# Computing the next pass's normalised, transposed input inside the current pass's output projection

## The chip, the cores and the metric

One Trainium2 chip, eight NeuronCores, one launch. The metric is device time in microseconds of the slowest core, from the first to the last instruction. Every core runs the same program. Cores 0 to 3 and 4 to 7 compute the four prompt sequences (each sequence on two cores), and each core has 16 of the 128 sample rows.

## The reference, cut to what matters

Two layers. Each reads x (2048 tokens by 2048 columns per prompt sequence, plus the sample rows) and computes

```
h = rmsnorm(x, norm_g)            # x * rsqrt(mean(x*x) + eps) * g
p = h @ w_in                      # 2048 -> 6160 columns, split in 14 parts
o_a = gated linear attention(...) # each branch 512 wide, times its SiLU gate
o_b = spatial gating(...)
o_c = short convolution(...)
o_d = S5 state space scan + GLU(...)
x = x + concat(o_a, o_b, o_c, o_d) @ w_out
```

A last rmsnorm gives the output. The change is about the first and the last line: the norm of x that feeds `w_in`, and the product with `w_out` with its residual addition.

## The kernel before

**Staging.** `build_program` runs four passes in the order (layer 0, half 0), (0, 1), (1, 0), (1, 1). A half is 1024 prompt tokens in 8 tiles of 128 rows; half 1 has a ninth tile with the 16 sample rows. Ahead of each layer `layer_params` (L355) loads and derives its constants. `final_norm` (L1066) ends the program. Each pass is one call of `layer_pass(l, h)` (L503).

**Phase 0** (L512 to L537) makes hT, the normalised input in bf16, transposed so that columns lie on partitions. Per tile of 128 rows: SP loads 128x2048 f32 into one of two xt buffers (L520); ACT squares it with a row sum (L521), takes the square root (L524); DVE takes the reciprocal (L527); ACT scales x into xn in bf16 (L529); PE transposes xn in 16 blocks, four to a PSUM bank, through banks 6 and 7 (L350 in `transpose_to`); DVE multiplies each group of four by the norm weights into hT (L534). The tiles are issued one after the other. With two xt and two xn buffers the load of a tile can run while the tile ahead of it is worked on.

**The middle** (L543 to L786) is the input projections (L322, L338) and the four branches, which write mT, 16 blocks by 1040 tokens.

**The output projection** (L790 to L807). The outer loop runs over 8 column blocks of 256 (`cb_`), the inner one over the 8 or 9 token tiles. For each of the 64 or 72 steps: SP loads the 128x256 f32 piece of x into one of six buffers xo (L799), PE runs 16 matmuls of 128x256 into one of six PSUM banks (L802), DVE adds the two (L805), SP stores the sum (L807). POOL loads the weights of a block, 128x16x256, into one of two buffers (L293 in `load_w`); it waits until the matmuls that read the buffer's old content have ended.

**What sets the order.** `Prog` writes one instruction list per engine, in the order of the Python calls, and each instruction has its semaphore waits just ahead of it in that same list (L122 to L136). Nothing is reordered later. All loads and stores of the output projection and of phase 0 are on SP's list:

```
799: P.dma("xo%d" % b, xo[b][0:rows, :], ..., w=["xo%d" % b])
...
807: P.dma("xs%d" % b, ..., xo[b][0:rows, :], r=["xo%d" % b], w=["xscratch"])
```

So SP holds load n, store n, load n+1, store n+1, and store n waits for addition n. `P.barrier()` makes the next instruction of each engine except POOL wait for all that was issued before it. PE's matmul n of the output projection waits, by its PSUM bank, for addition n-6.

**Ticks.** `tick()` (L259) advances a generator that is held in `TICK[0]` to its next `yield`; the S5 scan uses it to put its steps between projection matmuls. At the output projection it is empty in the kernel before.

Of the kernel before, what the change touches and what calls it, by code (L numbers as in the profile page):

```python
# [7 lines left out]
BF16 = mybir.dt.bfloat16  # L8
# [3 lines left out]
D = 2048  # L12
PT = 6160
NS = 16
# [7 lines left out]
DUMP = None  # L22
# [139 lines left out]
def build_program():  # L162
    nc = bass.Bass("TRN2", target_bir_lowering=False)
    P = Prog(nc)

    def din(name, shape):
        return nc.dram_tensor(name, list(shape), F32, kind="ExternalInput").ap()
# [4 lines left out]
    xp = din("xp", [2048, D]); xs = din("xs", [NS, D])  # L172
# [19 lines left out]
    x1 = nc.dram_tensor("x1s", [2048 + NS, D], F32, kind="Internal").ap()  # L192
    x2 = nc.dram_tensor("x2s", [2048 + NS, D], F32, kind="Internal").ap()
# [63 lines left out]
    TICK = [None]  # L257

    def tick():  # L259
        gen = TICK[0]  # L260
        if gen is not None:
            try:
                next(gen)
            except StopIteration:
                TICK[0] = None

    CV = Carver()
# [6 lines left out]
    def bc(ap, shape):  # L274
        return ap.to_broadcast(list(shape))
# [20 lines left out]

    def token_blocks(NT):
        out = []
        t = 0
        while t < NT:  # L300
            n = min(512, NT - t)
            out.append((t, n))
            t += n
        return out
# [3 lines left out]
    def next_ps(lo=0, hi=6):  # L308
        i = lo + psrr["i"] % (hi - lo)
        psrr["i"] += 1  # L310
        return psb[i], "ps%d" % i

    def proj_fm(l, c0, ncols, NT, evac, rows=128):
        for b0 in range(0, ncols, 256):
            nb = min(256, ncols - b0)
            wv, wk = load_w(w_in[l, :, c0 + b0:c0 + b0 + nb])
            for f0 in range(0, nb, 128):
                m = min(128, nb - f0)
                for (t0, n) in token_blocks(NT):
                    pt, pk = next_ps()  # L320
                    for k in range(16):
                        P.pe(lambda e, k=k, pt=pt, wv=wv, f0=f0, m=m, t0=t0, n=n: e.matmul(  # L322
                            pt[0:m, 0:n], lhsT=wv[:, k, f0:f0 + m], rhs=hT[:, k, t0:t0 + n],
                            start=(k == 0), stop=(k == 15)), r=[wk, "hT"], w=[pk])
                    evac((b0 + f0) // 128, t0, n, pt[0:m, 0:n], pk)
                    tick()
# [17 lines left out]
    def transpose_to(dst_fn, src_ap, rows, ncol_tiles, dt, skey, evac):  # L344
        pt, pk = next_ps(6, 8)
        idn = identb if dt == BF16 else ident
        pv = pt[:].bitcast(BF16)[:, 0:ncol_tiles * 128] if dt == BF16 else pt[:, 0:ncol_tiles * 128]
        pv = pv.rearrange("p (a b) -> p a b", a=ncol_tiles)
        for j in range(ncol_tiles):
            P.pe(lambda e, j=j, pv=pv: e.transpose(pv[:, j, 0:rows], src_ap[0:rows, j * 128:(j + 1) * 128],  # L350
                                                   idn[0:rows, 0:rows]),
                 r=[skey, "ident", "identb"], w=[pk])
        evac(pv[:, :, 0:rows], pk)
# [146 lines left out]
            dbg_dump("BL", BL[:], ["BL"]); dbg_dump("CL", CL[:], ["CL"])  # L500
            dbg_dump("cr", cr_, ["cr"]); dbg_dump("ci", ci_, ["ci"]); dbg_dump("BBr", BBr, ["BBr"]); dbg_dump("CMr", CMr, ["CMr"])

    def layer_pass(l, h):  # L503
        NT = 1024 + (NS if h == 1 else 0)
        tiles = [(i * 128, 128) for i in range(8)] + ([(1024, NS)] if h == 1 else [])
        xin = (xp, xs) if l == 0 else (x1[0:2048, :], x1[2048:2048 + NS, :])
        xout = (x1[0:2048, :], x1[2048:2048 + NS, :]) if l == 0 else (x2[0:2048, :], x2[2048:2048 + NS, :])

        def xrows(pair, ti, rows):
            return pair[0][h * 1024 + ti * 128:h * 1024 + ti * 128 + rows, :] if rows == 128 else pair[1]  # L510

        P.barrier()  # L512
        CV.reset()
        xt = [CV.get([128, D]) for _ in range(2)]
        xn = [CV.get([128, D], BF16) for _ in range(2)]
        junk = CV.get([128, D], BF16)
        ssq = CV.get([128, 20])
        for ti, (t0, rows) in enumerate(tiles):
            b = ti % 2
            P.dma("xl%d" % b, xt[b][0:rows, :], xrows(xin, ti, rows), w=["xt%d" % b])  # L520
            P.act(lambda e, b=b, rows=rows, ti=ti: e.activation(out=junk[0:rows, :], in_=xt[b][0:rows, :], func=AF.Square,  # L521
                                                                accum_out=ssq[0:rows, ti:ti + 1]),
                  r=["xt%d" % b], w=["junk", "ssq%d" % ti])
            P.act(lambda e, rows=rows, ti=ti: e.activation(out=ssq[0:rows, ti:ti + 1], in_=ssq[0:rows, ti:ti + 1], func=AF.Sqrt,  # L524
                                                           scale=1.0 / D, bias=epsb[0:rows, :]),
                  r=["ssq%d" % ti, "epsb"], w=["ssq%d" % ti])
            P.dve(lambda e, rows=rows, ti=ti: e.reciprocal(out=ssq[0:rows, ti:ti + 1], in_=ssq[0:rows, ti:ti + 1]),  # L527
                  r=["ssq%d" % ti], w=["ssq%d" % ti])
            P.act(lambda e, b=b, rows=rows, ti=ti: e.activation(out=xn[b][0:rows, :], in_=xt[b][0:rows, :], func=AF.Copy,  # L529
                                                                scale=ssq[0:rows, ti:ti + 1]),  # L530
                  r=["xt%d" % b, "ssq%d" % ti], w=["xn%d" % b])
            for k4 in range(4):
                def ev(pv, pk, k4=k4, t0=t0, rows=rows):
                    P.dve(lambda e: e.tensor_tensor(out=hT[:, 4 * k4:4 * k4 + 4, t0:t0 + rows], in0=pv,  # L534
                                                    in1=bc(ng[:, l, 4 * k4:4 * k4 + 4].unsqueeze(2), [128, 4, rows]), op=ALU.mult),
                          r=[pk, "ng"], w=["hT"])
                transpose_to(None, xn[b][:, k4 * 512:(k4 + 1) * 512], rows, 4, BF16, "xn%d" % b, ev)  # L537

        if (SUB if h == 1 else STAGE) < 2:
            return  # L540
# [7 lines left out]
        def ev_q(ft, t0, n, pv, pk):  # L548
            P.act(lambda e: e.activation(out=qT[:, ft, t0:t0 + n], in_=pv, func=AF.Copy), r=[pk], w=["qT"])
        proj_fm(l, SEG["q"], 256, NT, ev_q)  # L550

# [236 lines left out]
        if (SUB if h == 1 else STAGE) < 6:  # L788
            return
        P.barrier()  # L790
        CV.reset()
        xo = [CV.get([128, 256]) for _ in range(6)]
        cnt = 0
        for cb_ in range(8):
            wv, wk = load_w(w_out[l, :, cb_ * 256:(cb_ + 1) * 256])
            for ti, (t0, rows) in enumerate(tiles):
                b = cnt % 6
                cnt += 1
                P.dma("xo%d" % b, xo[b][0:rows, :], xrows(xin, ti, rows)[:, cb_ * 256:(cb_ + 1) * 256], w=["xo%d" % b])  # L799
                pt, pk = next_ps()  # L800
                for k in range(16):
                    P.pe(lambda e, k=k, pt=pt, wv=wv, t0=t0, rows=rows: e.matmul(pt[0:rows, 0:256], lhsT=mT[:, k, t0:t0 + rows],  # L802
                                                                                rhs=wv[:, k, :], start=(k == 0), stop=(k == 15)),
                         r=[wk, "mT", "mT3"], w=[pk])
                P.dve(lambda e, b=b, pt=pt, rows=rows: e.tensor_tensor(out=xo[b][0:rows, :], in0=pt[0:rows, 0:256], in1=xo[b][0:rows, :],  # L805
                                                                      op=ALU.add), r=[pk, "xo%d" % b], w=["xo%d" % b])
                P.dma("xs%d" % b, xrows(xout, ti, rows)[:, cb_ * 256:(cb_ + 1) * 256], xo[b][0:rows, :], r=["xo%d" % b], w=["xscratch"])  # L807

    def gla_samples(l, qT, kT, vtok, alrT, gla_out):
        g = CV.get  # L810
# [289 lines left out]
    def dump():  # L1100
        dh = nc.dram_tensor("dbg_h", [128, 16 * 1040], BF16, kind="ExternalOutput").ap()
        dm = nc.dram_tensor("dbg_m", [128, 16 * 1040], BF16, kind="ExternalOutput").ap()
        P.barrier()
        P.dma("st", dh, hT[:].rearrange("p a b -> p (a b)"), r=["hT"])
        P.dma("st", dm, mT[:].rearrange("p a b -> p (a b)"), r=["mT", "mT3"])
        P.barrier()

    if STAGE >= 99:
        for l in range(2):
            layer_params(l)  # L1110
            for h in range(2):
                layer_pass(l, h)
                if DUMP == (l, h):
                    dump()
        final_norm()
    else:
        layer_params(0)
        if STAGE >= 1:
            layer_pass(0, 0)
        if STAGE >= 7:  # L1120
            layer_pass(0, 1)
        if STAGE >= 8:
            final_norm()
# [45 lines left out]
```

How the kernel before makes its waits and increments, by code:

```python
            def run(phys, eng, last=False):  # L120
                have = {}
                for fn, waits, q, inc in self.ops[phys]:
                    for s, v in waits.items():
                        if have.get(s, 0) < v:
                            eng.wait_ge(sems[s], v)
                            have[s] = v
                    if DEBUG_EMIT:
                        try:
                            fn(eng).then_inc(sems[q], inc)
                        except Exception as ex:
                            msg = str(ex)[:300]
                            if msg not in ERRS:
                                ERRS[msg] = (phys, q)
                                print("EMIT-ERR", phys, q, msg, flush=True)
                        continue
                    fn(eng).then_inc(sems[q], inc)
                if last:
                    for q, v in final.items():
                        eng.wait_ge(sems[q], v)
```

## Time and profile before

| | us |
|---|---|
| median of 2 runs | 7025.67 (6991.74 to 7059.6) |
| profiled execution, its own time | 7068.86 |
| span of its slowest core (core 3), the one shown | 7067.3 |
| spans of the eight cores | 6943.1 to 7067.3 |
| mean granted TensorE clock, cores 0 to 3 / 4 to 7 | 0.691 / 0.706 |

Times in the rows below are microseconds from the start of core 3's span unless they are marked ns. Each timeline row gives start, duration, engine, line, operation, output and input, count, and in brackets how long the engine was idle before it and what ended that. SPq rows are issues of DMAs, not their transfers. The granted clock is a share of full speed.

### The profile page before, as it was taken

The page shows a single profiled execution, that of the slowest core. Times are in us where ns is not written, and L with a number is a line of the kernel's source. Part 1 is how long each engine was busy: PE and PEld are TensorE (multiplying, and loading weights), DVE is VectorE, ACT ScalarE, POOL GpSimd, SP SyncE. Part 2 cuts the span into 40 slices and gives each one's busy share as a digit, 9 for nine tenths or more (in the row PEclk, how much of TensorE's full clock was granted, in tenths as well). Part 3 has the DMA queues.
Part 4 walks back from the last instruction along what each step waited for, and adds up shares of the span by engine and source line. Part 5 has one row for each costly group of instructions (what it writes and reads, how often), then busy time and mean ns, then how long its engine had stood idle before and what let it go on. Part 6 is the DMA issues. An engine that isn't in the chain of part 4 may idle for free.

```text
span 7067.3 us, 56056 instructions; the slowest of 8 cores (6943.1 to 7067.3 us)
## 1 busy us (share of the span) xinstructions
PE 3037.6 (43%) x17848; PEld 1765.4 (25%) x17848; DVE 2546.2 (36%) x5767; ACT 920.3 (13%) x1668; POOL 154.2 (2%) x138
## 2 busy tenths in 40 slices
PE   0635333563726333645216533337553533245530
PEld 0312221242413122323113212214322311222420
DVE  2134555401042665320041255562012266552011
ACT  0231011001221111100022211100022110110001
POOL 0000000000000000000000000000000000000000
PEclk9857666776757666768656666667875766567875
DMA  2312101244302001233313110104440200014334
GB/s 25 72 12 30 18 10 15 36 85 106 37 14 36 12 12 13 30 37 77 60 53 36 24 17 8 18 12 70 90 87 12 50 12 12 1 25 39 78 95 158
DMA packets 420790, 289.23 MB, mean 41 GB/s; under 512 B 69810, under 2 KB 409300, under 8 KB 411988
## 3 DMA queue, kind: packets, MB, share of 16 engines
q0 software_dynamic: 273504, 135.54, 15.4%
q1 hardware_dynamic: 146996, 150.11, 7.8%
q8 instruction: 148, 2.42, 0.2%
q14 instruction: 142, 1.16, 0.1%
HBM read 365.17 MB, written 55.94 MB: 60 GB/s over the span
## 4 chain that ended last, share of the span: by engine, by line
PE 32%; DVE 24%; DMA 19%; issue 14%; ACT 8%; SPq 2%; DVEq 1%; ACTq 0%; POOLq 0%; POOL 0%
PE psb L322 20%; DMA sb_arena<-xp 6%; DMA sb_arena<-x1s 6%; PE psb L338 4%; DVE sb_arena L924 2%; DVE sb_arena L922 2%; DVE psb L921 2%; DVE psb L972 2%; DMA sb_arena<-x2s 2%; DVE sb_arena L805 2%; DMA sb_wbuf<-w_in 1%; PE psb L802 1%; SPq L91 1%; ACT sb_arena L981 1%; DVE psb L969 1%
## 5 line engine op out<-in xcount | busy, mean ns | idle before, releaser
L322 PE MATMUL psb<-sb_hT,sb_wbuf 128*128 128x512 bf16 (+2 forms) x6560 | 1444.3, 384 | 33.0 <-ACT sb_Sbf L675 10.6
L802 PE MATMUL psb<-sb_wbuf,sb_mT 128*128 128x256 bf16 (+1 forms) x4352 | 660.2, 319 | 495.9 <-DVE sb_arena L805 448.2
L322 PEld LDWEIGHTS psb<-sb_hT,sb_wbuf 128*128 128x128 bf16 (+1 forms) x6560 | 613.6, 108 | 821.6 <-issue 510.8
L987 PE MATMUL psb<-sb_arena,sb_CL 128*128 128x128 bf16 x512 | 128.6, 301 | 1430.5 <-ACT sb_arena L980 821.2
L802 PEld LDWEIGHTS psb<-sb_wbuf,sb_mT 128*128 128x128 bf16 (+1 forms) x4352 | 472.5, 112 | 684.2 <-issue 571.1
L805 DVE TENSOR_TENSOR sb_arena<-psb,sb_arena 128x256 f32<-128x256 f32 (+1 forms) x272 | 115.2, 424 | 1105.2 <-DMA sb_arena<-xp 477.2
L987 PEld LDWEIGHTS psb<-sb_arena,sb_CL 128*128 128x128 bf16 x512 | 64.9, 127 | 1453.4 <-issue 1453.4
L921 DVE TENSOR_TENSOR psb<-psb,sb_TC 128x512 f32<-128x512 f32 x256 | 178.4, 697 | 474.5 <-ACT sb_arena L692 268.0
L338 PE MATMUL psb<-sb_wbuf,sb_hT 128*128 128x256 bf16 (+1 forms) x2176 | 326.2, 326 | 31.5 <-DMA sb_wbuf<-w_in 31.5
L350 PE MATMUL psb<-sb_identb,sb_arena 128*128 128x128 bf16 (+1 forms) x744 | 102.7, 295 | 476.5 <-DVE sb_arena L587 167.1
L980 ACT ACTIVATE sb_arena<-sb_arena 128x512 bf16<-128x512 f32 x128 | 80.6, 630 | 1600.9 <-DVE sb_arena L925 1600.9
L338 PEld LDWEIGHTS psb<-sb_wbuf,sb_hT 128*128 128x128 bf16 (+1 forms) x2176 | 252.4, 117 | 99.1 <-issue 34.1
L622 DVE SCALAR_TENSOR_TENSOR sb_arena<-sb_arena 128x256 bf16<-128x256 f32 x32 | 13.6, 425 | 639.6 <-ACT sb_arena L620 639.6
L969 DVE TENSOR_TENSOR_SCAN psb<-sb_MAG,sb_Xc,sb_arena 128x128 f32<-128x128 f32 x512 | 239.8, 468 | 0.2
L972 DVE TENSOR_TENSOR_SCAN psb<-sb_MAG,sb_Xc,sb_arena 128x128 f32<-128x128 f32 x512 | 237.7, 464 | 0.4
L91 POOL DMA_DIRECT2D sb_wbuf<-w_in x100 | 114.2, 1142 | 5261.7 <-PE psb L322 2240.3
L350 PEld LDWEIGHTS psb<-sb_identb,sb_arena 128*128 128x128 bf16 (+1 forms) x744 | 64.3, 127 | 516.4 <-issue 516.4
L521 ACT ACTIVATE sb_arena<-sb_arena 128x2048 bf16<-128x2048 f32 (+1 forms) x34 | 64.5, 1896 | 916.0 <-DMA sb_arena<-xp 466.0
L923 DVE TENSOR_TENSOR psb<-psb,sb_TC 128x512 f32<-128x512 f32 x256 | 176.5, 689 | 0.0
L922 DVE TENSOR_TENSOR sb_arena<-psb,sb_TS 128x512 f32<-128x512 f32 x256 | 174.1, 680 | 0.1
L924 DVE TENSOR_TENSOR sb_arena<-psb,sb_TS 128x512 f32<-128x512 f32 x256 | 173.9, 679 | 0.0
L925 DVE TENSOR_TENSOR sb_arena<-psb,sb_arena 128x512 f32<-128x512 f32 x256 | 173.7, 679 | 0.0
(237 smaller groups left out, 3219.4 us busy)
## 6 DMA issues: line engine op xcount, KB each, us to landing
sb_wbuf<-w_in POOLq DMA_DIRECT2D x96, 1024.0 KB, 9.3
sb_wbuf<-w_out POOLq DMA_DIRECT2D x32, 1024.0 KB, 10.8
sb_arena<-x1s SPq DMA_DIRECT2D x129, 128.0 KB, 2.8
sb_arena<-xp SPq DMA_DIRECT2D x16, 1024.0 KB, 4.8
sb_arena<-xp SPq DMA_DIRECT2D x128, 128.0 KB, 2.9
x1s<-sb_arena SPq DMA_DIRECT2D x128, 128.0 KB, 2.2
sb_arena<-x1s SPq DMA_DIRECT2D x16, 1024.0 KB, 5.9
x2s<-sb_arena SPq DMA_DIRECT2D x128, 128.0 KB, 1.8
```

The source lines that it names most:

```text
L91: self._rec(phys, q, lambda e: e.dma_start(out=out, in_=in_, **kw), r, w, 16)
L322: P.pe(lambda e, k=k, pt=pt, wv=wv, f0=f0, m=m, t0=t0, n=n: e.matmul(pt[0:m, 0:n], lhsT=wv[:, k, f0:f0 + m], rhs=hT[:, k, t0:t0 + n], star ...
L338: P.pe(lambda e, k=k, pt=pt, wv=wv, b0=b0, nb=nb, t0=t0, rows=rows: e.matmul(pt[0:rows, b0:b0 + nb], lhsT=hT[:, k, t0:t0 + rows], rhs=wv[: ...
L802: P.pe(lambda e, k=k, pt=pt, wv=wv, t0=t0, rows=rows: e.matmul(pt[0:rows, 0:256], lhsT=mT[:, k, t0:t0 + rows], rhs=wv[:, k, :], start=(k = ...
L805: P.dve(lambda e, b=b, pt=pt, rows=rows: e.tensor_tensor(out=xo[b][0:rows, :], in0=pt[0:rows, 0:256], in1=xo[b][0:rows, :], op=ALU.add), r ...
L921: P.dve(lambda e: e.tensor_tensor(out=a1p, in0=src_r, in1=tc, op=ALU.mult), r=keys_r + ["TC"], w=[ak])
L922: P.dve(lambda e: e.tensor_tensor(out=a2, in0=src_i, in1=ts, op=ALU.mult), r=keys_r + ["TS"], w=["a2"])
L923: P.dve(lambda e: e.tensor_tensor(out=a3p, in0=src_i, in1=tc, op=ALU.mult), r=keys_r + ["TC"], w=[bk])
L924: P.dve(lambda e: e.tensor_tensor(out=a4, in0=src_r, in1=ts, op=ALU.mult), r=keys_r + ["TS"], w=["a4"])
L969: P.dve(lambda e, j=j, gp=gp: e.tensor_tensor_scan(out=Wr[:, j, :], data0=bc(MAG[:, gp:gp + 1], [128, 128]), data1=Er[:, j, :], initial=Xc ...
L972: P.dve(lambda e, j=j, gp=gp: e.tensor_tensor_scan(out=Wi[:, j, :], data0=bc(MAG[:, gp:gp + 1], [128, 128]), data1=Ei[:, j, :], initial=Xc ...
L987: P.pe(lambda e, pt=pt, gp=gp, j=j: e.matmul(pt[:, 0:128], lhsT=CL[:, gp, 0, :], rhs=Xr[:, j, :], start=(j == 0), stop=False), r=["CL", "X ...
```

## The change

Phase 0 becomes a generator, `phase0_gen(l, h, base)`, that yields after each tile and takes its buffers from the arena at `base`. Pass (0, 0) still runs it at its start. In the three passes that have a successor, the output projection puts the successor's generator into `TICK[0]`, with its buffers behind the six xo buffers, and calls `tick()` after every eighth step; what is left runs after the last step. The successor then skips its own phase 0 and the barrier ahead of it. `layer_params(1)` now comes after phase 0 of pass (1, 0).

```diff
-    def layer_pass(l, h):
-        NT = 1024 + (NS if h == 1 else 0)
+    def phase0_gen(l, h, base):
         tiles = [(i * 128, 128) for i in range(8)] + ([(1024, NS)] if h == 1 else [])
         xin = (xp, xs) if l == 0 else (x1[0:2048, :], x1[2048:2048 + NS, :])
...
-        P.barrier()
-        CV.reset()
-        xt = [CV.get([128, D]) for _ in range(2)]
-        xn = [CV.get([128, D], BF16) for _ in range(2)]
-        junk = CV.get([128, D], BF16)
-        ssq = CV.get([128, 20])
+        cv = Carver()
+        cv.reset(base, base + 30 * 1024)
+        xt = [cv.get([128, D]) for _ in range(2)]
+        xn = [cv.get([128, D], BF16) for _ in range(2)]
+        junk = cv.get([128, D], BF16)
+        ssq = cv.get([128, 20])
         for ti, (t0, rows) in enumerate(tiles):
...
                 transpose_to(None, xn[b][:, k4 * 512:(k4 + 1) * 512], rows, 4, BF16, "xn%d" % b, ev)
+            yield
+
+    def layer_pass(l, h, p0done=False, nxt=None):
...
+        if not p0done:
+            P.barrier()
+            for _ in phase0_gen(l, h, 0):
+                pass
...
         P.barrier()
-        CV.reset()
+        CV.reset(0, 8 * 1024)
         xo = [CV.get([128, 256]) for _ in range(6)]
         cnt = 0
+        if nxt is not None:
+            TICK[0] = phase0_gen(nxt[0], nxt[1], 8 * 1024)
         for cb_ in range(8):
...
                 P.dma("xs%d" % b, xrows(xout, ti, rows)[:, cb_ * 256:(cb_ + 1) * 256], xo[b][0:rows, :], r=["xo%d" % b], w=["xscratch"])
+                if cnt % 8 == 0:
+                    tick()
+        while TICK[0] is not None:
+            tick()
...
-        for l in range(2):
-            layer_params(l)
-            for h in range(2):
-                layer_pass(l, h)
+        order = [(0, 0), (0, 1), (1, 0), (1, 1)]
+        for i_, (l, h) in enumerate(order):
+            if h == 0:
+                layer_params(l)
+            layer_pass(l, h, p0done=(i_ > 0), nxt=(order[i_ + 1] if i_ + 1 < len(order) else None))
```

## Rows read from the trace of the kernel before

**Rows 1.** The page: the engines' busy time.
```profile
PE 3037.6 (43%) x17848; PEld 1765.4 (25%) x17848; DVE 2546.2 (36%) x5767; ACT 920.3 (13%) x1668; POOL 154.2 (2%) x138
```

**Rows 2.** Busy time by window: the output projection of pass (0, 0). PE, PEld, DVE, ACT, POOL, granted clock, DMA share, GB/s.
```profile
1416.00:1709.00 293.00, 162.46 (x1009) 114.32 (x1007) 27.15 (x64) 0.00 (x0) 9.13 (x8) 0.75 0.44 86
```

**Rows 3.** The page's groups: the addition of the output projection, all four passes.
```profile
L805 DVE TENSOR_TENSOR sb_arena<-psb,sb_arena 128x256 f32<-128x256 f32 (+1 forms) x272 | 115.2, 424 | 1105.2 <-DMA sb_arena<-xp 477.2
```

**Rows 4.** Timeline of all engines in the middle of the output projection of pass (0, 0).
```profile
1500.44 0.42 DVE L805 TENSOR_TENSOR sb_arena<-psb,sb_arena 128x256 f32<-128x256 f32 x1 [3.42 <-DMA sb_arena<-xp]
...
1501.28 1.14 POOL L91 DMA_DIRECT2D sb_wbuf<-w_out  x1 [37.54 <-PE psb L802]
1501.42 0.38 SPq L91 DMA_DIRECT2D sb_arena<-xp  x1
1504.75 0.42 DVE L805 TENSOR_TENSOR sb_arena<-psb,sb_arena 128x256 f32<-128x256 f32 x1 [3.88 <-DMA sb_arena<-xp]
...
1505.32 1.91 PE L802 MATMUL psb<-sb_wbuf,sb_mT 128*128 128x256 bf16 x16 [1.94 <-DVE sb_arena L805]
...
1512.46 0.42 DVE L805 TENSOR_TENSOR sb_arena<-psb,sb_arena 128x256 f32<-128x256 f32 x1 [7.29 <-DMA sb_arena<-xp]
```

**Rows 5.** Timeline of PE there: the matmuls that begin at 1513.03.
```profile
1513.03 3.57 PE L802 MATMUL psb<-sb_wbuf,sb_mT 128*128 128x256 bf16 x16 [5.81 <-DVE sb_arena L805]
```

**Rows 6.** Timeline from the last addition of pass (0, 0) into phase 0 of (0, 1).
```profile
1708.55 0.42 DVE L805 TENSOR_TENSOR sb_arena<-psb,sb_arena 128x256 f32<-128x256 f32 x1 [3.54 <-DMA sb_arena<-xp]
...
1717.05 1.91 ACT L521 ACTIVATE sb_arena<-sb_arena 128x2048 bf16<-128x2048 f32 x1 [357.17 <-DMA sb_arena<-xp]
...
1719.13 1.28 ACT L524 ACT_TABLE_LOAD   x1
```

**Rows 7.** Timeline of one tile in the middle of that phase 0.
```profile
1729.11 2.00 ACT L529 ACTIVATE sb_arena<-sb_arena 128x2048 bf16<-128x2048 f32 x1 [3.27 <-DVE sb_arena L527]
1731.01 1.89 ACT L521 ACTIVATE sb_arena<-sb_arena 128x2048 bf16<-128x2048 f32 x1
...
1731.25 1.01 PE L350 MATMUL psb<-sb_identb,sb_arena 128*128 128x128 bf16 x8 [3.30 <-ACT sb_arena L529]
...
1733.09 0.29 ACT L524 ACTIVATE sb_arena<-sb_arena,sb_epsb 128x1 f32<-128x1 f32 x1
...
1733.64 0.58 PE L350 MATMUL psb<-sb_identb,sb_arena 128*128 128x128 bf16 x4 [0.28 <-DVE sb_hT L534]
...
1734.53 0.69 DVE L534 TENSOR_TENSOR sb_hT<-psb,sb_ng 128x512 bf16<-128x512 bf16 x1 [0.17 <-DVE sb_hT L534]
```

**Rows 8.** Timeline of pass (1, 0): the end of the parameters, and its first tile's root and scaling.
```profile
3639.38 0.18 DVE L494 TENSOR_SCALAR sb_CL<-sb_arena 128x32 bf16<-128x32 f32 x1
...
3647.99 0.29 ACT L524 ACTIVATE sb_arena<-sb_arena,sb_epsb 128x1 f32<-128x1 f32 x1
...
3648.65 2.00 ACT L529 ACTIVATE sb_arena<-sb_arena 128x2048 bf16<-128x2048 f32 x1 [0.36 <-DVE sb_arena L527]
```

**Rows 9.** DMA issues in two phases 0: KB each, median us from issue to landing.
```profile
sb_arena<-xp SPq DMA_DIRECT2D x8, 1024.0 KB, 4.8
...
sb_arena<-x1s SPq DMA_DIRECT2D x8, 1024.0 KB, 5.9
```

**Rows 10.** Timeline where phase 0 of (0, 1) ends: last full tile, sample tile, first projection.
```profile
1772.84 0.69 DVE L534 TENSOR_TENSOR sb_hT<-psb,sb_ng 128x512 bf16<-128x512 bf16 x1 [0.17 <-DVE sb_hT L534]
...
1777.45 0.22 DVE L534 TENSOR_TENSOR sb_hT<-psb,sb_ng 128x64 bf16<-128x64 bf16 x1 [0.17 <-PE psb L350]
...
1778.24 44.32 PE L322 MATMUL psb<-sb_hT,sb_wbuf 128*128 128x512 bf16 x240 [0.97 <-DVE sb_hT L534]
```

**Rows 11.** Timelines: first projection of (1, 0); last addition of (1, 0); first projection of (1, 1).
```profile
3699.64 6.80 PE L322 MATMUL psb<-sb_hT,sb_wbuf 128*128 128x512 bf16 x23 [1.57 <-DVE sb_hT L534]
...
5145.50 0.42 DVE L805 TENSOR_TENSOR sb_arena<-psb,sb_arena 128x256 f32<-128x256 f32 x1 [4.80 <-DMA sb_arena<-x1s]
...
5214.80 10.53 PE L322 MATMUL psb<-sb_hT,sb_wbuf 128*128 128x512 bf16 x55 [0.97 <-DVE sb_hT L534]
```

More of the change, by code:

```diff
@@ L501, in s5_params @@
             dbg_dump("cr", cr_, ["cr"]); dbg_dump("ci", ci_, ["ci"]); dbg_dump("BBr", BBr, ["BBr"]); dbg_dump("CMr", CMr, ["CMr"])
-    def layer_pass(l, h):
-        NT = 1024 + (NS if h == 1 else 0)
+    def phase0_gen(l, h, base):
         tiles = [(i * 128, 128) for i in range(8)] + ([(1024, NS)] if h == 1 else [])
         xin = (xp, xs) if l == 0 else (x1[0:2048, :], x1[2048:2048 + NS, :])
-        xout = (x1[0:2048, :], x1[2048:2048 + NS, :]) if l == 0 else (x2[0:2048, :], x2[2048:2048 + NS, :])
         def xrows(pair, ti, rows):
             return pair[0][h * 1024 + ti * 128:h * 1024 + ti * 128 + rows, :] if rows == 128 else pair[1]
-        P.barrier()
-        CV.reset()
-        xt = [CV.get([128, D]) for _ in range(2)]
-        xn = [CV.get([128, D], BF16) for _ in range(2)]
-        junk = CV.get([128, D], BF16)
-        ssq = CV.get([128, 20])
+        cv = Carver()
[4 more added lines that the diff above has]
+        ssq = cv.get([128, 20])
         for ti, (t0, rows) in enumerate(tiles):
@@ L537, in layer_pass, with xrows @@
                 transpose_to(None, xn[b][:, k4 * 512:(k4 + 1) * 512], rows, 4, BF16, "xn%d" % b, ev)
+            yield
+    def layer_pass(l, h, p0done=False, nxt=None):
+        NT = 1024 + (NS if h == 1 else 0)
+        tiles = [(i * 128, 128) for i in range(8)] + ([(1024, NS)] if h == 1 else [])
+        xin = (xp, xs) if l == 0 else (x1[0:2048, :], x1[2048:2048 + NS, :])
+        xout = (x1[0:2048, :], x1[2048:2048 + NS, :]) if l == 0 else (x2[0:2048, :], x2[2048:2048 + NS, :])
+        def xrows(pair, ti, rows):
+            return pair[0][h * 1024 + ti * 128:h * 1024 + ti * 128 + rows, :] if rows == 128 else pair[1]
+        if not p0done:
+            P.barrier()
+            for _ in phase0_gen(l, h, 0):
+                pass
         if (SUB if h == 1 else STAGE) < 2:
@@ L1108, in build_program @@
     if STAGE >= 99:
-        for l in range(2):
-            layer_params(l)
-            for h in range(2):
-                layer_pass(l, h)
-                if DUMP == (l, h):
-                    dump()
+        order = [(0, 0), (0, 1), (1, 0), (1, 1)]
[3 more added lines that the diff above has]
+            layer_pass(l, h, p0done=(i_ > 0), nxt=(order[i_ + 1] if i_ + 1 < len(order) else None))
+            if DUMP == (l, h):
+                dump()
         final_norm()
```

## The prediction

> **What bounds the kernel now.** I read the page first. No engine is busy for more than 43% of the span [rows 1]. So the stages have limits of their own, and only the two that the change touches matter. For them I used windows, then timelines.
>
> The output projection: in pass (0, 0) it lasts 293 us for 64 steps, 4.6 us each, in which DVE works 27 us and PE 162 us [rows 2]. Over all 272 additions DVE waited 1105.2 us, 4.06 us ahead of each, mostly for the piece of x [rows 3]. The timeline shows the ring: an addition ends at 1500.86, SP issues its store and then the next load at 1501.42, 0.56 us later, and the next addition begins at 1504.75 when that load is there [rows 4]. SP cannot issue load n+1 earlier, as store n stands ahead of it and waits for addition n. The path is add, store issue, load, add. PE is not on it: its 16 matmuls take 1.9 to 3.6 us and then PE waits for an addition to free a bank [rows 4, 5]; it runs up to six steps ahead.
>
> Phase 0: nothing else runs. From the last addition of pass (0, 0), over at 1708.97, to the first projection matmul at 1778.24 are 69.3 us [rows 6, 10]. For (1, 1) it is 5145.92 to 5214.80, 68.9 us [rows 11]. For (1, 0) it begins after the parameters, 3639.56 to 3699.64, 60.1 us [rows 8, 11]. In its middle it is a pipeline over two buffers: ACT's squaring of the next tile begins as the scaling of this one ends [rows 7].
>
> **What it adds.** A tick stands after step 8, 16 and so on. It issues one load of 1 MB (SP), four ACT instructions, the reciprocal and four multiplications (DVE), 16 transposes (PE). All of it is behind step 8k and ahead of step 8k+1 on each list. On SP the 1 MB load stands behind store 8k, which waits for addition 8k. On PE the transposes stand ahead of the matmuls of step 8k+1, and their wait for xn holds back everything behind them. So PE stops after step 8k until the tile is there, and ring and lead drain, and then nothing is left to add: the path runs through the whole tile. Its parts, from the end of addition 8k to the start of addition 8k+1:
>
> - to the issue of the 1 MB load, 0.56 us, as for any load [rows 4];
> - landing: 4.8 us from the input tensor, 5.9 from x1 [rows 9]. 7 of the 22 ticks counted below read the former, 15 the latter; I take 5.3, in the middle;
> - squaring with its sum to the root, 1731.01 to 1733.09, 2.08 [rows 7];
> - root to scaling, 3647.99 to 3648.65, 0.66, taken where DVE has nothing else to do [rows 8];
> - scaling to the first transpose, 1729.11 to 1731.25, 2.14 [rows 7];
> - transposes, 1731.25 to the end of the last group at 1734.22, 2.97; DVE's multiplications overlap them, and the last lies beside the next matmuls [rows 7];
> - the 16 matmuls of step 8k+1: 3.57 us after 5.81 us of idleness, against 1.91 where PE had been working [rows 4, 5]. PE is idle for over 10 us here, so I take 3.57. A matmul of 256 columns in 223 ns is the 1.2 GHz level;
> - to the addition, 0.1, between nothing and the 0.31 us from the last transposes' end at 1734.22 to their multiplication at 1734.53 [rows 7].
>
> Sum 17.4 us, in place of the 4.06 us that an addition waits today: 13.3 us more per tick. Afterwards the ring runs as before at about 4.5 us a step (4.06 of waiting and the addition's 0.42), slower than PE even at 3.57 us, so nothing is caught up and nothing more is lost. The piece of x for step 8k+1 is loaded meanwhile, but store 8k+1 blocks SP from loading more than this one.
>
> How many ticks stand between steps: passes (0, 0) and (1, 0) have 64 steps, so 7, the eighth falling after the last step. Pass (0, 1) has 72 steps and its successor 8 tiles, so all 8. Together 22, and 22 x 13.3 = 293 us. The first squaring of each pass's phase brings a table load of 1.28 us [rows 6]; it now stands in a tick: 3.8 us. Added: 297 us.
>
> **What it removes.** After (0, 0): of the 69.3 us, the last tick and the sample tile stay. 0.56 + 5.3 + 2.08 + 0.66 + 2.14, then 3.97 to the last multiplication (1731.25 to 1735.22), 4.14 for the 16-row tile (1773.53 to 1777.67) and 0.57 to the first matmul [rows 7, 10]: 19.4 us. Gain 49.9. After (1, 0) likewise 68.9 - 19.4 = 49.5. Before (1, 0) all tiles are done, and only the 0.6 us of the barrier remain: 60.1 - 0.6 = 59.5. Removed: 158.9 us.
>
> **At no cost.** The weights: POOL issues a load when PE has left the buffer, at 1501.28 for instance, and the addition that is late by it stands at 1512.46, so a burst lasts some 10 us [rows 4]. PE needs about 20 us for the eight steps after a tick (an estimate: two at 3.57, six at 1.9 to 2.3) and the ring about 36, so the burst is over before the next tick's load. The load of the second w_in block begins some 25 us ahead of the first projection, which itself works on the first block for about half of the 44 us of its 240 matmuls [rows 10]. The bank counter moves by 4 in a tick, but the banks are drained by then. If that cover is gone, see the first rival.
>
> **Sum.** 297 - 159 = +138 us on the profiled execution's 7068.9 us, 2.0%. The profiled execution is 0.6% above the median of 7025.67; scaled to that the change is +138, and the forecast is 7164 us.
>
> Bounds of a tick: with a landing of 4.8 us and matmuls in 1.91 us it is 15.2 us, 11.2 more, net +91. With a landing of 6.0 and a collision with a weight load (below) 22 us, 18 more, net +241.
>
> **A rule beside it.** The Trainium skill, in "TensorE: Matmul & The Clock Gate", section "Architectural detail: the array is 16× 32×32, not 1× 128×128" (and again in "Step-by-step: what each phase is for"), says that PE may pull weight loads ahead of running matmuls, while the matmuls keep program order. By that rule the matmuls of step 8k+1 can't pass the waiting transposes; that is the sum above, and by the opposite it would be the second rival's.
>
> **Rivals.**
>
> 1. The tick's load meets the weights. The addition at 1512.46, whose piece of x was loaded inside a weight burst, waited 7.29 us where the one ahead of it waited 3.88 [rows 4], 3.4 us more. For 1 MB I take 4 us, 22 times: 88 us more, 7252 us. Against it: the timing of the bursts above. For it: that timing rests on how fast PE rebuilds its lead. The Trainium skill ("DMA: Bandwidth & Descriptors", "Queues, rings and completion order") says that each DMA engine serves the queues that have work in turn, a packet at a time; so neither load would go first, and the 3.4 us agree.
>
> 2. The work hides. The place is PE's list: if PE's lead of six steps (about 27 us) covered the 13 us from issue to xn, the ring would only see the 1 MB load ahead of a small one, some 0.4 us of issue and 5.3 - 3.3 = 2.0 us more of landing (3.3 from the load at 1501.42 to its addition [rows 4]). 22 x 2.4 + 3.8 - 158.9 = -102 us, 6924 us; with everything hidden -155 us, 6871. It decides at 158.9 - 3.8 = 155 over 22, 7.0 us per tick: below it the change gains. For it: DVE, ACT and DMA are mostly free in this stage [rows 2]. Against it: the load can't be issued before addition 8k, and by then the lead is used up.
>
> 3. The transposes wake the clock. They run for 3 us ahead of step 8k+1. If its matmuls then ran in 1.91 us, each tick costs 1.7 us less: +101 us, 7127 us. For it: matmuls of a step in an unbroken run of steps took 1.91 us [rows 4]. Against it: the one row after a long idle time has 3.57 for all sixteen [rows 5]. I count it as part of the range.
>
> **Chances.** Forecast with its spread (net +91 to +190) 0.70, of it a little under half above the 2% line; rival 1 0.16; rival 2 0.10, of it 0.04 beyond -2%; the rest for anything else with a small effect. Two per cent, 140 us, is about what a measurement of this kernel tells from no change, and the forecast lies just under it. Faster by more 0.05, within 0.47, slower by more 0.48. The range leaves out rival 2 and takes in rival 1 and the lower bound: 7085 to 7262 us.
>
> **What would show it.** In the changed profile DVE's waits at L805 hold 22 of about 17 us, 13 us above the usual; PE's idle time ahead of L350 in the output projection is ended by ACT's L529; the 1 MB loads are issued about 0.6 us after an addition; the first projection of (0, 1) follows the last addition by about 19 us, that of (1, 0) follows the parameters at once; the output projections of the first three passes grow by about 94 to 108 us and the fourth not at all. Waits of 20 us or more would speak for rival 1, under 7 us for rival 2. The forecast is wrong if ticks are late by less because a transfer lands sooner, or if the ring behind a tick is slower than 4.5 us a step.

## The result and the profile after

The changed kernel takes 7143.36 us (median of 11 runs, 7125.49 to 7227.53), the one before 7016.70 (10 runs beside it, 6989.31 to 7060.95). The measured ratio is 1.0196, with a 95% interval from 1.0156 to 1.0237: slower, by about 2%. The two medians alone are 126.7 us apart, 1.8%. The forecast was 7164 us from a median of 7025.67 (1.0197). The profiled execution took 7170.06 us; its slowest core is core 4, with a span of 7168.5. Some executions of a program on eight cores are slower, with one die at a lower granted clock: all ratios and times below leave those out, except ringspread's row of the stage table, whose profile is of such a run.

The page's groups, changed kernel (the addition of the output projection is now L819, its matmuls L816, ACT's scaling L526):

```profile
L816 PE MATMUL psb<-sb_wbuf,sb_mT 128*128 128x256 bf16 (+1 forms) x4352 | 559.7, 295 | 163.6 <-DVE sb_arena L819 115.6
L350 PE MATMUL psb<-sb_identb,sb_arena 128*128 128x128 bf16 (+1 forms) x744 | 102.7, 294 | 1036.6 <-ACT sb_arena L526 792.5
...
L819 DVE TENSOR_TENSOR sb_arena<-psb,sb_arena 128x256 f32<-128x256 f32 (+1 forms) x272 | 115.3, 424 | 1059.5 <-PE psb L816 369.4
```

L350 is where the change shows: PE sits idle 792.5 us ahead of transposes until ACT has scaled a tile, and 163.6 us ahead of the projection's own matmuls, where it had been 495.9. The addition's row would mislead: its idle time even fell, from 1105.2 us [rows 3] to 1059.5. A tick now splits DVE's wait among the reciprocal, the multiplications and the addition, so one has to measure from addition to addition.

Windows over the four output projections, changed kernel (PE, PEld, DVE, ACT, POOL, granted clock, DMA share, GB/s), the first of which answers to [rows 2]:

```profile
1386.00:1775.00 389.00, 138.66 (x1120) 115.08 (x1118) 47.68 (x99) 31.36 (x29) 9.13 (x8) 0.67 0.39 83
3130.00:3548.00 418.00, 155.65 (x1263) 126.30 (x1261) 53.90 (x112) 35.66 (x33) 6.85 (x6) 0.68 0.32 76
4903.00:5274.00 371.00, 137.37 (x1118) 114.36 (x1115) 47.65 (x99) 31.37 (x29) 9.13 (x8) 0.68 0.39 87
6644.00:6938.00 294.00, 156.70 (x1134) 115.05 (x1132) 30.46 (x72) 0.00 (x0) 6.85 (x6) 0.86 0.37 80
```

Three projections have grown and the fourth, which has no successor, has not. ACT now works in them, yet the DMA share fell: the stage is not fuller, it is longer.

One tick, timeline of all engines, changed kernel:

```profile
1470.59 0.42 DVE L819 TENSOR_TENSOR sb_arena<-psb,sb_arena 128x256 f32<-128x256 f32 x1 [3.92 <-DMA sb_arena<-xp]
...
1471.51 0.94 SPq L91 DMA_DIRECT2D sb_arena<-xp  x2
1476.77 1.91 ACT L518 ACTIVATE sb_arena<-sb_arena 128x2048 bf16<-128x2048 f32 x1 [45.63 <-DMA sb_arena<-xp]
...
1478.87 0.29 ACT L521 ACTIVATE sb_arena<-sb_arena,sb_epsb 128x1 f32<-128x1 f32 x1
...
1479.52 2.00 ACT L526 ACTIVATE sb_arena<-sb_arena 128x2048 bf16<-128x2048 f32 x1 [0.36 <-DVE sb_arena L524]
1481.67 1.01 PE L350 MATMUL psb<-sb_identb,sb_arena 128*128 128x128 bf16 x8 [31.52 <-ACT sb_arena L526]
...
1484.44 16.49 PE L816 MATMUL psb<-sb_wbuf,sb_mT 128*128 128x256 bf16 x128
...
1488.23 0.42 DVE L819 TENSOR_TENSOR sb_arena<-psb,sb_arena 128x256 f32<-128x256 f32 x1 [2.59 <-PE psb L816]
```

From 1471.01 to 1488.23 are 17.22 us. PE had been idle for 31.52 us, since 1450.15. It had ended the matmuls of step 16 some 20 us before the addition of step 16, and its lead could not go on: the next entries of its list were transposes of a tile that had not been loaded.

The clock in the second half of this tick (same columns as above):

```profile
1481.00:1488.00 7.00, 5.53 (x33) 4.03 (x34) 2.77 (x4) 0.52 (x1) 0.00 (x0) 0.50 0.00 0
```

The granted clock is 0.50, the lower of its two levels (1.2 GHz of 2.4), through the transposes and the matmuls behind them.

The two ends of a projection, timeline, changed kernel: the last addition of (0, 0), its last 1 MB load, the first projection of (0, 1); and the end of the parameters ahead of (1, 0).

```profile
1774.23 0.42 DVE L819 TENSOR_TENSOR sb_arena<-psb,sb_arena 128x256 f32<-128x256 f32 x1 [3.48 <-DMA sb_arena<-xp]
...
1775.25 0.33 SPq L91 DMA_DIRECT2D sb_arena<-xp  x1
...
1781.29 1.91 ACT L518 ACTIVATE sb_arena<-sb_arena 128x2048 bf16<-128x2048 f32 x1 [46.23 <-DMA sb_arena<-xp]
...
1794.13 0.22 DVE L531 TENSOR_TENSOR sb_hT<-psb,sb_ng 128x64 bf16<-128x64 bf16 x1 [0.17 <-PE psb L350]
1796.23 15.94 PE L322 MATMUL psb<-sb_hT,sb_wbuf 128*128 128x512 bf16 x79 [2.28 <-issue]
...
3721.70 0.18 DVE L494 TENSOR_SCALAR sb_CL<-sb_arena 128x32 bf16<-128x32 f32 x1
3722.45 12.79 PE L322 MATMUL psb<-sb_hT,sb_wbuf 128*128 128x512 bf16 x45 [14.76 <-DVE sb_CL L494]
```

The stage table below is worked out from such timelines of all eight cores, the median core of each stage. "P" is a projection from the start of its first addition to the end of its last. "S01" and "S23" run from the last addition of (0, 0) and (1, 0) to the next pass's first projection matmul. "S12" is phase 0 of (1, 0) with the barrier behind it, wherever it stands. "Tick" is the mean wait from the end of addition 8k to the start of addition 8k+1 on the slowest core, over the 22 places. The rows below the first two are the experiments.

| kernel | P00 | P01 | P10 | P11 | S01 | S12 | S23 | tick |
|---|---|---|---|---|---|---|---|---|
| before | 295.9 | 308.2 | 282.3 | 297.7 | 69.7 | 60.1 | 70.1 | 3.8 |
| changed | 389.2 | 416.9 | 375.7 | 296.0 | 21.8 | 0.6 | 22.3 | 17.8 |
| late | 294.5 | 308.2 | 280.3 | 294.3 | 67.2 | 58.3 | 67.2 | 3.8 |
| loadearly | 326.4 | 346.3 | 317.3 | 295.3 | 12.6 | 0.6 | 12.6 | 8.8 |
| normearly | 313.4 | 328.0 | 302.3 | 292.9 | 9.2 | 0.6 | 9.3 | 6.6 |
| spread | 314.6 | 327.3 | 305.7 | 294.9 | 2.5 | 0.6 | 2.7 | 4.1 |
| notrans | 327.6 | 345.9 | 319.0 | 293.8 | 20.3 | 0.6 | 20.2 | 9.2 |
| ring | 186.1 | 185.4 | 195.3 | 197.7 | 74.6 | 60.2 | 73.9 | 1.9 |
| ringafter | 282.4 | 314.5 | 299.7 | 194.2 | 28.1 | 0.6 | 30.8 | 25.3 |
| ringspread | 202.5 | 206.2 | 213.6 | 195.4 | 11.2 | 0.6 | 11.4 | 3.0 |

Before to changed: the three projections grew by 93.3 + 108.7 + 93.4 = 295.4 us, the stretches shrank by 47.9 + 59.5 + 47.8 = 155.2. That is +140.2 us; the medians of the runs differ by 126.7. The other stages account for the rest, by a few us each and both ways, among them S5 and projection stages that the change does not touch.

### The profile page after: what moved, and what is told of

Read it like the earlier page. It is cut to its first block, busy times and chain, and to the rows that moved or that the text cites. A ratio compares the mean times of both kernels' runs of the same rounds, so it can differ in the third digit from the quotient of the medians.

```text
span 7168.5 us, 55871 instructions; the slowest of 8 cores (7070.7 to 7168.5 us)
## 1 busy us (share of the span) xinstructions
PE 2908.4 (41%) x17848; PEld 1733.5 (24%) x17848; DVE 2548.9 (36%) x5767; ACT 921.0 (13%) x1667; POOL 154.2 (2%) x138
## 4 chain that ended last, share of the span: by engine, by line
PE 34%; DVE 23%; DMA 18%; issue 13%; ACT 8%; SPq 1%; DVEq 1%; ACTq 0%; POOLq 0%
PE psb L322 19%; DMA sb_arena<-x1s 6%; DMA sb_arena<-xp 5%; PE psb L338 4%; PE psb L816 4%; DVE sb_arena L942 2%; DVE sb_arena L940 2%; DVE psb L939 2%; DMA sb_arena<-x2s 2%; DVE psb L990 2%; DVE sb_arena L819 1%; SPq L91 1%; ACT sb_arena L999 1%; PE psb L350 1%; DVE psb L987 1%
## 5 line engine op out<-in xcount | busy, mean ns | idle before, releaser
L322 PE MATMUL psb<-sb_hT,sb_wbuf 128*128 128x512 bf16 (+2 forms) x6560 | 1425.6, 381 | 50.8 <-DVE sb_CL L494 14.8
L816 PE MATMUL psb<-sb_wbuf,sb_mT 128*128 128x256 bf16 (+1 forms) x4352 | 559.7, 295 | 163.6 <-DVE sb_arena L819 115.6
L350 PE MATMUL psb<-sb_identb,sb_arena 128*128 128x128 bf16 (+1 forms) x744 | 102.7, 294 | 1036.6 <-ACT sb_arena L526 792.5
L816 PEld LDWEIGHTS psb<-sb_wbuf,sb_mT 128*128 128x128 bf16 (+1 forms) x4352 | 450.1, 105 | 270.3 <-issue 186.9
L819 DVE TENSOR_TENSOR sb_arena<-psb,sb_arena 128x256 f32<-128x256 f32 (+1 forms) x272 | 115.3, 424 | 1059.5 <-PE psb L816 369.4
L350 PEld LDWEIGHTS psb<-sb_identb,sb_arena 128*128 128x128 bf16 (+1 forms) x744 | 64.2, 127 | 1076.9 <-issue 1076.9
```

## The experiments

**late: no tick between the steps.** The whole phase runs after the last step.

```diff
-                if cnt % 8 == 0:
-                    tick()
         while TICK[0] is not None:
             tick()
```

> The changed kernel without the tick between the steps: the whole phase 0 of the next pass runs after the last step of the output projection, still without its own barrier. Theory (each tick puts a whole tile's load, norm and transposes on the path of the output projection): the projections fall back to the 296, 308 and 282 us of the kernel before, the stretches around them to about 68, 60 and 68 us, and the time to about 7015 us, as before. Rival (the loss comes from the other buffers, the missing barrier or the clock, not from the place of the ticks): it stays at about 7143 us.

Measured: ratio 0.9957 (0.9911 to 1.0003) to the kernel before. The three projections are back within 2 us of it, the stretches at 67.2, 58.3 and 67.2. So the buffers' new places, the missing barrier and the parameters' order cost nothing; the place of the ticks costs it all. What is left is about 2 us a stretch: in the kernel before, SP issues the first 1 MB load 2.50 us after the last addition, as the barrier waits for the last store to land, and here after 0.50.

**loadearly: only the 1 MB loads one tick earlier.** One load is issued ahead of the first step; each tick issues the next tile's.

```diff
+        load(0)
+        yield
+        for ti in range(n):
+            if ti + 1 < n:
+                load(ti + 1)
+            norm(ti)
+            for k4 in range(4):
+                group(ti, k4)
+            yield
```

> The changed kernel, but each tile's 1 MB load is issued one tick earlier. Theory: the wait of the addition behind a tick falls from 17.7 us to about 9.2, because the landing (5.3) is gone and ACT's squaring and root (2.1 and some) run ahead too, as only the reciprocal stands behind an addition; left are reciprocal and scaling 2.5, transposes 3.0, matmuls 3.6. 22 x (9.2 - 4.1) = 112 us in place of 295, so about 6970 us. Rival 1 (it is the sharing of the DMA engines between the 1 MB loads, the weights and the pieces of x): the same bytes move in the same stage, so within 30 us of 7143.

Measured: two runs of 6925.28 and 6915.14 us, ratio 0.9877 (0.9764 to 0.9989): faster than the kernel before, by an interval that ends just short of no change. The same bytes move in the same stage and the wait behind a tick is half. One tick, timeline (the additions are L838):

```profile
1468.53 0.42 DVE L838 TENSOR_TENSOR sb_arena<-psb,sb_arena 128x256 f32<-128x256 f32 x1 [3.92 <-DMA sb_arena<-xp]
1468.87 0.15 DVE L529 RECIPROCAL sb_arena<-sb_arena 128x1 f32<-128x1 f32 x1
...
1469.12 2.00 ACT L531 ACTIVATE sb_arena<-sb_arena 128x2048 bf16<-128x2048 f32 x1 [34.21 <-DVE sb_arena L529]
...
1471.27 1.01 PE L350 MATMUL psb<-sb_identb,sb_arena 128*128 128x128 bf16 x8 [23.84 <-ACT sb_arena L531]
...
1477.26 0.42 DVE L838 TENSOR_TENSOR sb_arena<-psb,sb_arena 128x256 f32<-128x256 f32 x1 [2.02 <-PE psb L835]
```

The reciprocal follows the addition without a gap: landing, squaring and root were done long before, on lists of their own. ACT waited 34.21 us for an instruction of 0.15 us that stood behind an addition on DVE. The projections grew by 30.5 + 38.1 + 35.0 = 103.6 us; 112 had been expected. The time is below the 6970 us of the expectation because the stretches S01 and S23 also fell, to 12.6 us, which it had not counted.

**normearly: the norm one tick earlier too.**

```diff
+        load(0)
+        load(1)
+        norm(0)
+        yield
+        for ti in range(n):
+            for k4 in range(4):
+                group(ti, k4)
+            if ti + 1 < n:
+                norm(ti + 1)
+            if ti + 2 < n:
+                load(ti + 2)
+            yield
```

> As the run with early loads, but load and norm both lie one tick ahead, so that the scaled tile is ready when PE comes to its transposes. Theory: behind a tick only the alternation of the transposes with DVE's multiplications over two banks is left, about 2.4 us, and the matmuls, 3.6: a wait of about 6.1 us, 2.0 above the usual; 45 us in all, about 6905 us. Rival 1 (contention): within 30 us of 7143. Rival 3 of the prediction (the clock): if PE stays warm the matmuls take 1.9 us, the wait is about 4.4, and it is another 35 us less.

Measured: 6881.74 us, ratio 0.9819 (0.9753 to 0.9886), faster than before. The projections grew by 17.5 + 19.8 + 20.0 = 57 us; 45 had been expected. Timeline of a tick (the additions are L841, the matmuls L838):

```profile
1465.29 0.42 DVE L841 TENSOR_TENSOR sb_arena<-psb,sb_arena 128x256 f32<-128x256 f32 x1 [3.76 <-DMA sb_arena<-xp]
1465.62 0.68 DVE L540 TENSOR_TENSOR sb_hT<-psb,sb_ng 128x512 bf16<-128x512 bf16 x1
...
1466.32 0.83 SPq L91 DMA_DIRECT2D sb_arena<-xp  x2
...
1466.45 0.59 PE L350 MATMUL psb<-sb_identb,sb_arena 128*128 128x128 bf16 x4 [23.84 <-DVE sb_hT L540]
...
1467.69 6.54 PE L838 MATMUL psb<-sb_wbuf,sb_mT 128*128 128x256 bf16 x47
...
1472.07 1.91 ACT L523 ACTIVATE sb_arena<-sb_arena 128x2048 bf16<-128x2048 f32 x1 [0.95 <-DMA sb_arena<-xp]
1472.40 0.42 DVE L841 TENSOR_TENSOR sb_arena<-psb,sb_arena 128x256 f32<-128x256 f32 x1 [3.44 <-PE psb L838]
```

PE did two groups of transposes ahead, filled banks 6 and 7, and then waited 23.84 us for the first multiplication, which stands behind the addition. The wait of 6.6 us on the mean looks like the 6.1 of the theory, but its cause is another. The row of the addition names PE; single matmul records of this tick show the sixteenth matmul over at 1470.85, 1.5 us before the addition. What landed last is the piece of x for this step, at 1472.31, 0.1 us ahead of it. SP had issued it right behind the next 1 MB load (the two issues at 1466.32), and it took 5.6 us, where the pieces that stand behind no 1 MB load and beside no weight load take 3.0 on the mean. In 16 of the 22 ticks, on each of the eight cores, the addition starts within 0.15 us of that landing, and in 4 or 5 right behind the matmuls. So with the norm a tick ahead, the transposes and matmuls are mostly hidden, and the 1 MB load that stands ahead of a small one bounds the tick.

This run therefore does not decide on the prediction's third rival, a clock woken by the transposes: with the matmuls 1.7 us shorter most of these waits would be the same. The granted clock decides it, below.

**spread: one piece behind each step.** Each group of four transposes, the next tile's norm, and the load after that have a step of their own.

```diff
+            for k4 in range(4):
+                group(ti, k4)
+                yield
+            if ti + 1 < n:
+                norm(ti + 1)
+            yield
+            if ti + 2 < n:
+                load(ti + 2)
+            yield
+            yield
...
-                if cnt % 8 == 0:
-                    tick()
+                tick()
```

> Load, norm and each group of four transposes of the next pass's tiles are put behind different steps, one piece per step, with load and norm one tile ahead. Theory: no wait of a whole tile is left; what remains is the 1 MB load ahead of a small one, 2.4 us each, about 60 us, and two of the three stretches after a projection shrink to the 2 us of the barrier: about 6890 us. Rival 1 (contention): within 30 us of 7143.

Measured: two runs of 6874.96 and 6872.64 us, within 10 us of normearly's. The stretches are at 2.5 and 2.7, and the old places wait 4.1 us, yet the projections grow by 18.7 + 19.1 + 23.4 = 61 us, as the 60 for the 1 MB loads ahead of small ones had it. The wait has moved to the step behind such a load, timeline (the additions are L844):

```profile
1461.11 0.42 DVE L844 TENSOR_TENSOR sb_arena<-psb,sb_arena 128x256 f32<-128x256 f32 x1 [3.92 <-DMA sb_arena<-xp]
...
1462.13 0.82 SPq L91 DMA_DIRECT2D sb_arena<-xp  x2
...
1469.15 0.43 DVE L844 TENSOR_TENSOR sb_arena<-psb,sb_arena 128x256 f32<-128x256 f32 x1 [7.62 <-DMA sb_arena<-xp]
```

Away from weight loads, a piece of x issued behind a 1 MB load lands after 5.2 us on the mean and its addition waits 6.4 (12 such steps); the others land after 3.0 and wait 3.7. That is about 2.5 us for each of 24 full tiles, and it is the same cost that bounds normearly, so spreading the rest gained next to nothing in the projections.

**notrans: what the transposes have to do with it.** This kernel leaves out the transposes of the 128-row tiles and their multiplications in the three interleaved phases, so the later passes work on the first half's rows; its time stands for the loads, ACT's work and the reciprocals alone.

```diff
-            for k4 in range(4):
+            for k4 in range(4 if base == 0 or rows != 128 else 0):
```

> The changed kernel with the transposes of the 128-row tiles and their multiplications left out of the phases that run inside a projection (hT keeps the first half's rows there); loads, ACT's work and the reciprocal stay at their places. Theory: PE no longer waits for the tile, so its lead covers it; the addition behind a tick waits only for DVE's reciprocal, which needs landing, squaring and root: 0.6 + 5.3 + 2.1 + 0.4 = 8.4 us, and as PE has run ahead the addition follows at once: about 8.7 us in place of 17.7. The projections grow by about 22 x 4.6 = 100 us instead of 295, and the time is about 6950 us. Rival (contention of the transfers): the wait stays near 17.

Measured: 6928.71 us, ratio 0.9906 (0.9874 to 0.9937), projections +31.7, +37.7 and +36.7 = 106.1 us. Timeline:

```profile
1466.66 2.17 SPq L91 DMA_DIRECT2D sb_arena<-xp  x2
1472.39 1.91 ACT L518 ACTIVATE sb_arena<-sb_arena 128x2048 bf16<-128x2048 f32 x1 [36.86 <-DMA sb_arena<-xp]
...
1474.88 0.16 DVE L524 RECIPROCAL sb_arena<-sb_arena 128x1 f32<-128x1 f32 x1 [8.72 <-ACT sb_arena L521]
1475.05 0.42 DVE L819 TENSOR_TENSOR sb_arena<-psb,sb_arena 128x256 f32<-128x256 f32 x1
```

DVE alone blocks for 8.72 us, ahead of a reciprocal of 0.16, and the addition follows at once, as PE's result is ready. So the 17.8 us are in two parts of about the same size: 9 that DVE would lose even without PE, and 9 of scaling, transposes and matmuls at the lower clock, for which PE's place in line is the cause.

**ring: the small loads freed, nothing interleaved.** The kernel before, with the load of step n+3 where that of step n stood.

```diff
-                P.dma("xo%d" % b, xo[b][0:rows, :], ..., w=["xo%d" % b])
+                if cnt - 1 + AHEAD < len(steps):
+                    load_xo(cnt - 1 + AHEAD)
```

with AHEAD = 3 and the first three loads ahead of the loop.

> The kernel before, with the loads of the pieces of x issued three steps ahead of the store that they stood behind. Theory (the projection is bound by the ring add, store issue, load, add): the ring is gone and PE or the DMA engines bound the step, 2.2 to 2.5 us instead of 4.5; four projections of about 155 to 180 us instead of 282 to 308, some 500 us less, about 6500 us. Rival (PE or the DMA engines bound it now): no more than 60 us less.

Measured: one run of 6599.65 us beside 6983.22 to 7010.70 of the kernel before, 5.5 to 5.9% less; with one run there is no interval. The projections take 185 to 198 us, 2.6 to 3.1 a step, more than the 2.2 to 2.5 of the expectation and far from the 4.5. The window over the one of (0, 0), same columns as above:

```profile
1390.00:1577.00 187.00, 127.64 (x1010) 102.39 (x1008) 27.16 (x64) 0.00 (x0) 9.13 (x8) 0.88 0.67 130
```

PE is busy for 68% and the DMA engines for 67% of it, up from 55% and 44% [rows 2]. The order of SP's list was the bound, and neither PE nor the transfers were.

Why not 2.2 to 2.5 us a step? What SP waited for over this projection, in the kernel before (first line) and here (the other two): us in total, times, longest.

```profile
SPq L125 <- DVE sb_arena L805: 233.3, 63, 7.2
```

```profile
SPq L125 <- DMA x1s<-sb_arena: 122.5, 59, 5.8
SPq L125 <- DVE sb_arena L815: 5.7, 5, 2.5
```

Here SP waits for the landing of the store ahead. All these stores name `xscratch` as what they write, though they write different places, so `Prog` makes store n wait until store n-1 has landed. In the kernel before, that landing (2.1 us in the median) was over before the next addition: none of 268 stores was issued within 0.15 us of it. In ring 265 of 268 were. So a second order in SP's list took over when the first had gone. What the kernel would take without it was not tried.

**ringafter: the change on top of the freed loads.**

> The changed kernel with the same earlier loads of the pieces of x. Theory: the chain of a tick doesn't depend on the ring, so each still costs about 17.5 us, now against a usual step wait of about 2 us: 22 x 15.5 = 340 added and 155 removed, some 185 us above the run that has only the earlier loads. Rival (the ring makes the tick slow): the change is worth its 155 us here.

Measured: three runs of 6767.23 to 6781.10 us, ratio 0.9685 (0.9651 to 0.9718) to the kernel before, so 168 to 181 us above ring's one run, where some 185 had been expected. The projections grew by 96.3 + 129.1 + 104.4 = 330 us against ring, near the 340 expected, but the parts are not as expected. Timeline of a tick (the additions are L829):

```profile
1445.83 0.42 DVE L829 TENSOR_TENSOR sb_arena<-psb,sb_arena 128x256 f32<-128x256 f32 x1 [1.32 <-PE psb L826]
1446.20 1.14 POOL L91 DMA_DIRECT2D sb_wbuf<-w_out  x1 [39.50 <-PE psb L826]
...
1455.87 0.33 SPq L91 DMA_DIRECT2D x1s<-sb_arena  x1
1456.24 0.93 SPq L91 DMA_DIRECT2D sb_arena<-xp  x2
1463.19 1.91 ACT L518 ACTIVATE sb_arena<-sb_arena 128x2048 bf16<-128x2048 f32 x1 [37.12 <-DMA sb_arena<-xp]
...
1474.65 0.42 DVE L829 TENSOR_TENSOR sb_arena<-psb,sb_arena 128x256 f32<-128x256 f32 x1 [2.59 <-PE psb L826]
```

Here a tick costs 28.4 us, 25.3 on the mean. SP comes to the 1 MB load only 10 us after the addition. Its list is late by stores that wait for the store ahead: that one was issued at 1449.37 beside the weights, landed at 1455.80 after 6.4 us, and the next was issued at 1455.87. Over the 22 ticks the 1 MB load is issued 8.1 us after the addition (0.6 in the changed kernel) and lands 5.6 us later (5.5); these 7.5 us are what the tick costs more. The other steps pay less in turn, 1.3 to 1.8 us of waiting in most places, as all they need was loaded during the tick. The weights have a part in it, but mostly by way of the stores. Only two ticks had more than 5 us of the 1 MB load beside a weight load; it took 8.25 and 7.1 us to land there, and 4.8 to 6.9 in the others. In the eight ticks of (0, 1), most of them clear of weights, the load was still 2.3 to 9.7 us late.

**ringspread: both.**

> The spread version with the same earlier loads. Theory: the stretches around the projections shrink by 195 us; in the projections PE has 400 transposes more on what is now its own path, about 2.5 us a tile, and the DMA engines 25 MB more: 60 to 120 us. So 75 to 135 us below the run that has only the earlier loads, the fastest of all. Rival: PE or the transfers are now so tight that the interleaving gives all of it back.

Measured: two runs of 6480.73 and 6533.43 us, ratio 0.9303 (0.9244 to 0.9362) to the kernel before. The projections grew against ring by 16.4 + 20.8 + 18.3 = 55.5 us, the stretches shrank by 63.4 + 59.6 + 62.5 = 185.5, so 130 less by stages, 66 to 119 by the times (ring has but one); 75 to 135 had been expected. It is the fastest kernel of this study and faster than both of its start.

## Why the prediction was right

The time is 7143 us where 7164 stood, and the parts of the sum hold one by one. That the ratio agrees to the fourth figure (1.0196 and 1.0197) is luck: its interval is 0.8% wide, and the stages that the change does not touch moved too.

- **A tick lies on the path.** Expected 17.4 us, measured 17.22 in the one shown and 17.8 on the mean. By its terms: 0.5 to the load's issue (0.56); landing 5.26 (5.3); to the root 2.10 (2.08); to scaling 0.65 (0.66); to the transposes 2.15 (2.14); transposes 2.77 (2.97); matmuls and addition 3.79 (3.67). The mean lies 0.5 us above the one shown, by the first tick of a pass, 18.2 to 19.2 with its table load, and by landings of 5.1 to 6.8 us, 5.5 on the mean.
- **22 of them.** 297 us expected, 295.4 measured in the three projections; 94 and 108 a pass, measured 93 and 109. The fourth moved by -1.7 us. On the core shown, the additions at these 22 places had waited 3.8 us and not 4.06, so a tick added 14.0 us; the other steps gave some 15 us of the 308 back.
- **What goes.** 158.9 us expected, 155.2 measured. The stretch was 21.8 and 22.3, not 19.4. PE's first matmul comes 1.88 us after the last multiplication, where it came 0.57 after it [rows 10]; the row calls it issue. The barrier now is the first since the projection began, so more semaphores have moved since the last one. The traces show the waits one by one in PE's list: 5 ahead of this matmul in the kernel before, 17 now (on every core), 0.11 us apart though all but the first are long met. The 12 more make the 1.3 us. The rest is a last landing of 6.0 us (5.3).
- **Rival 1** did not come about in this kernel: no weight load is in flight in any of the 22 ticks of the core shown, as the timing of the bursts said. In ringafter ticks and weights do meet, and most of the loss comes by the stores ahead of the 1 MB load, which the rival did not name.
- **Rival 2**, hiding, fails by program order, and the experiments show that it can be had by another order: with the tile a tick ahead it costs 57 us in place of 295. What is left there is mostly what the rival's own price had, a 1 MB load ahead of a small one at 2.4 us each.
- **Rival 3** falls by the granted clock of the changed kernel: it is 0.50 at the first matmul of step 8k+1 in all 22 ticks, on every core. On the core shown the sixteen matmuls run at that level throughout in 14 of them (3.62 us from the first one's start to the last one's end), and in 8 the clock rises to 1.00 among them (2.8 to 3.5 us). So 3.57 was the right term, but the prediction's reason for it was thin. It took the 5.81 us of idleness ahead of one step as the cause, and 1.91 as the time "in an unbroken run of steps". The step that took 1.91 had 1.94 us of idleness ahead of it [rows 4], and in the same stretch of the kernel before this one has as much and took 3.57:

```profile
1497.16 3.57 PE L802 MATMUL psb<-sb_wbuf,sb_mT 128*128 128x256 bf16 x16 [1.86 <-DVE sb_arena L805]
```

- **The range.** Its ends, 7085 and 7262 us, are not sums of terms. The stated bounds of +91 and +241 on 7025.67 give 7117 and 7267.
- **A signal that was misread in advance.** The prediction named DVE's waits ahead of the addition as the sign (L805, now L819). The path from addition to addition has it (17 us), the row at L819 does not (2.59 of it), as the tick's other instructions on DVE take the wait.
- **Two pages of the Trainium skill.** By the Trainium skill's "TensorE: Matmul & The Clock Gate", "Step-by-step: what each phase is for", matmuls keep program order. The tick agrees: PE stood idle for 31.52 us ahead of transposes while the matmuls of the next step waited behind them. By the Trainium skill's "DMA: Bandwidth & Descriptors", "Queues, rings and completion order", each DMA engine serves the queues that have work in turn. That agrees with ringafter, where the two 1 MB loads that lay longest beside weights took 8.25 and 7.1 us to land, against 5.5 on the mean in the changed kernel, whose ticks are clear of weights.

## What to carry to other kernels

Work that is placed between the steps of a loop is not overlapped by being there: on lists that are worked off in order, as all of them are here, it costs its whole latency, from its load to its last result, unless each of its stages is issued a period ahead of the stage that needs it. Count that latency against what the steps wait for anyway, here 17.4 against 4.1 us, times the number of places; and look for the short instruction, like the 0.16 us reciprocal, that holds up a whole list. When the profile names an engine as what ended a wait, check when that engine was done: in normearly it had been for 1.5 us, and a landing was what came last. Before filling the gaps of a stage, ask what makes them: here it was a load behind a store on one queue, worth more than twice what the best interleaving gave.

## What the runs showed that was not expected

- A store ahead of a load on one issuing queue, where the store waits for the sum, bound a stage at 4.5 us a step. Three loads ahead gave 2.6 to 3.1, and 5.5% or more of the whole kernel, by one run.
- Behind that bound stood a second on the same list: each store waits until the store ahead has landed, because all name `xscratch`. It held up no store before, and 265 of 268 after.
- An interleaved 1 MB load costs about 2.5 us a tile even when everything else of it is hidden, 61 us over 24 full tiles: a piece of 128 KB issued behind it lands after 5.2 us where others take 3.0.
- A semaphore wait that is already met still took PE 0.11 us. Seventeen in a row ahead of the first projection matmul made 1.9 us.
- With the ring gone the same tick cost 25 us instead of 18, as SP came to its 1 MB load 8 us after the addition instead of 0.6. The cost of a bad placement grows when its surroundings get faster.
